# Sample attention: the masks of the selected keys come back from memory repeated for the heads, and GpSimd adds the bias to them

## The chip, the cores and the metric

The kernel runs on one core of one Trainium2 chip. A core has five engines that run their own instruction streams and meet at semaphores: TensorE (PE, matrix products into the eight banks of its accumulator memory), VectorE (DVE), ScalarE (ACT), GpSimd (POOL) and SyncE (SP), and 16 DMA engines that move data for all of them. The metric is the device time of one execution in microseconds (us): the median of repeated runs.

## The reference

The reference is one step of a one-layer decoder for 256 prompt tokens and for 8 samples of 8 new tokens each. The part that the change touches is the sparse attention of the samples: an indexer scores all keys, the best 256 of each query are selected, and the attention runs over these alone, with a bias that depends on the distance.

```python
def sparse_attend(q, k_sel, v_sel, q_pos, sel, rel_bias):
    dist = q_pos[None, :, None] - sel
    valid = dist >= 0
    bias = jnp.moveaxis(rel_bias[t5_bucket(dist)], -1, 2).astype(jnp.float32)
    logits = jnp.einsum('bqhd,bqkhd->bqhk', q, k_sel).astype(jnp.float32) * HEAD_DIM ** -0.5 + bias
    logits = jnp.where(valid[:, :, None, :], logits, -jnp.inf)
    p = jax.nn.softmax(logits, axis=-1)
    return jnp.einsum('bqhk,bqkhd->bqhd', p.astype(v_sel.dtype), v_sel)
...
def dsa_sample(l, q, k_new, v_new, iq, ik_new, iw, cache_k, cache_v, cache_idx_k, page_table, rel_bias, topk):
...
    sel = select_keys(indexer_scores(iq, iw, ik_all), q_pos, past + T, topk)
```

A sample has 16 heads of 64, 8 queries, 1024 past keys in 8 pages of 128 and 8 new keys. The kernel doesn't gather the selected keys: it computes the logits of all keys and adds a mask, 0 for a selected key and -1e30 for another.

## The kernel before

The whole step is one program of stages; a barrier of all engines stands between them. The stages here are dsa_select (scores and selection; VectorE writes the masks of all 64 queries to `nms`, one row of 1088 for each query), dsa_prompt (attention of the prompt, in 16 units) and sample_attention. Beside the attention, TensorE works off the input projection in small portions (`fill`, L362): its weights `w` come in chunks of 2 MB that SP loads (L349).

sample_attention goes through the 8 samples b. One sample's logits are 128 rows (16 heads x 8 queries) by 1024 past keys, in banks 2 and 3, 512 keys each. TensorE's order is logits(0), then for each b: logits(b+1), P(b), O(b).

- logits(b) (L1808): first the new keys' logits (L1802 to L1806). Then 16 turns: a turn transposes a pair of heads of four key pages (L1832) and does one portion of the projection; ScalarE copies the turned keys to `ktr` (L1891). After turns 5, 9 and 13 and at the end stands a group of four products (L1819), each of one pair of heads; two groups fill a bank. Ahead of a bank's first group stands the mask product (L1815): a constant 0/1 matrix `rep` of 64x128 times the 64x512 masks of all queries puts the row of each query of sample b on the rows of its 16 heads.
- P(b) (L1853): nine transposes of the normalized weights `lg`, with projection products between.
- O(b) (L1868): products with the value pages, two pages (a pair) at a time, four pairs; after the first pair stand eight projection products. `vp` holds six pages. So GpSimd, which issues the value loads (L1708), loads a pair as soon as the pair three before it is used up (semaphore `o_pair`): the fourth pair of O(b) is issued after the first pair of O(b), the three of O(b+1) after the second to fourth.

VectorE scales the logits of a bank and adds the bias `bs` in one instruction (L1961), once TensorE has finished that bank and P(b-1) has read `lg`; then it spreads the queries of b+1 (L1930), copies the new keys' logits (L1965; this third count of `lg_done` marks sample b as done), takes the row maximum (L1967), and ScalarE the exponent. The bias comes from memory once, at the start (L1766; 128x1088).

SP loads the key pages of sample b+2 in two halves of four, each when TensorE has turned that half of sample b+1 (counter `ktr_made`), with the projection's chunks between. The order on each engine is the order in which the code is written.

## Time and profile before

| | us |
|---|---|
| median of 3 runs | 2642.75 (2637.7 to 2643.95) |
| span of the profiled execution, first to last instruction | 2644.4 |
| TensorE busy, whole span | 2440.0 (92%) |
| VectorE busy | 693.3 (26%) |
| ScalarE busy | 423.3 (16%) |
| GpSimd busy | 122.2 (5%) |

The profiled execution has no time of its own in the list of runs; its span lies 1.65 above the median of the runs and 0.45 above the slowest. The sample attention runs from 493 to 850 us of that span. The profile is read by stretches: the busy time of each engine in a stretch, the clock that TensorE was granted there (1.00 is 2.4 GHz, 0.50 is 1.2 GHz) and the share of time in which the 16 DMA engines were busy. A view of waits says which engine stood still for whom.

### The profile page before, as it was taken

The numbers are of one execution on the slowest core, as the hardware profiler recorded it, in microseconds if no ns is written. First come the engines' busy times: TensorE is split into PE (matmuls) and PEld (weight loads), VectorE is DVE, ScalarE is ACT, GpSimd is POOL, SyncE is SP. The second block draws the span as 40 slices with busy tenths as digits, with TensorE's granted clock in tenths as the row PEclk, the third lists the DMA queues.
The fourth block names the chain that finished last, engine by engine and source line by source line (L and its number), as shares of the span: only waits on it lengthen the run. The fifth ranks groups of instructions, "written<-read, shape, count | busy, mean of one in ns | idle before, by whom it ended". The sixth has DMA issues, their size and how long they took to land. (4 is left out here: it accounts for less than half of the span.)

```text
span 2644.4 us, 36121 instructions
## 1 busy us (share of the span) xinstructions
PE 2440.0 (92%) x14768; PEld 1341.5 (51%) x14768; DVE 693.3 (26%) x1286; ACT 423.3 (16%) x887; POOL 122.2 (5%) x180
## 2 busy tenths in 40 slices
PE   7999999999997987878997987999999999999996
PEld 4656765655554667665445554344433333333332
DVE  1043902121212454554302122111211111111112
ACT  1021012333332332221012110000000000000001
POOL 0000002101010011210000000000000000000000
PEclk9999999999998899998998968999999999999998
DMA  5622453667775111015332153999999999999995
GB/s 168 193 65 64 127 162 109 234 226 269 275 255 191 57 59 34 7 28 176 122 140 104 56 193 122 419 409 405 404 403 397 382 393 404 389 404 404 404 420 233
DMA packets 198792, 615.12 MB, mean 233 GB/s; under 512 B 37566, under 2 KB 113149, under 8 KB 147501
## 3 DMA queue, kind: packets, MB, share of 16 engines
q1 hardware_dynamic: 186045, 572.68, 56.5%
q0 software_dynamic: 10272, 35.96, 4.2%
q10 hardware_dynamic: 2320, 4.23, 0.5%
q8 instruction: 120, 1.97, 0.3%
q14 instruction: 35, 0.29, 0.0%
HBM read 600.56 MB, written 15.01 MB: 233 GB/s over the span
## 5 line engine op out<-in xcount | busy, mean ns | idle before, releaser
L362 PE MATMUL bank<-ht,w 128*128 128x320 f32 (+1 forms) x1888 | 566.1, 441 | 3.7 <-PEq L1612 2.6
L2640 PE MATMUL bank<-wexp,fr 128*64 128x512 f32 x2048 | 446.7, 594 | 1.5 <-DVE fr L2551 1.5
L362 PEld LDWEIGHTS bank<-ht,w 128*128 128x128 f32 (+1 forms) x1888 | 341.4, 192 | 140.9 <-issue 30.3
L2640 PEld LDWEIGHTS bank<-wexp,fr 128*64 128x64 f32 x2048 | 146.2, 137 | 286.8 <-issue 285.7
L2693 PE MATMUL bank<-wexp,ut 128*64 128x512 f32 x1024 | 223.5, 594 | 11.5 <-ACT ut L2603 11.0
L2558 DVE TENSOR_TENSOR x<-x,bank 128x512 f32<-128x512 f32 x160 | 110.0, 688 | 377.0 <-PE bank L2652 368.9
L2693 PEld LDWEIGHTS bank<-wexp,ut 128*64 128x64 f32 x1024 | 72.0, 137 | 152.7 <-issue 136.5
L2620 PE MATMUL bank<-oh,hn 128*128 128x256 f32 x512 | 129.4, 396 | 7.0 <-DVE oh L2544 5.6
L2652 PE MATMUL bank<-ys,sg 128*128 128x512 f32 x256 | 115.8, 606 | 2.0 <-ACT sg L2593 2.0
L1241 PE MATMUL bank<-work,fr 128*128 128x512 f32 x256 | 116.1, 612 | 0.3 <-PEq L1259 0.3
L2620 PEld LDWEIGHTS bank<-oh,hn 128*128 128x128 f32 x512 | 93.1, 192 | 45.3 <-issue 27.5
L1120 PE MATMUL bank<-work 64*64 64x64 f32 (+1 forms) x944 | 84.4, 240 | 19.3 <-ACT work L895 8.5
L1891 ACT ACTIVATE work<-bank 128x512 f32<-128x512 f32 x128 | 75.8, 597 | 102.1 <-PE bank L1832 101.6
L2603 ACT ACTIVATE ut<-bank 128x512 f32<-128x512 f32 x16 | 9.6, 597 | 498.3 <-PE bank L2683 498.3
L1120 PEld LDWEIGHTS bank<-work 64*64 64x64 f32 x944 | 76.9, 134 | 24.0 <-DVE work L982 10.1
L1121 PE MATMUL bank<-work 64*64 64x64 f32 (+1 forms) x944 | 85.3, 241 | 0.0
L1832 PEld LDWEIGHTS bank<-cm,work 128*128 128x128 f32 x512 | 61.8, 143 | 42.3 <-issue 14.3
L2652 PEld LDWEIGHTS bank<-ys,sg 128*128 128x128 f32 x256 | 47.9, 192 | 69.0 <-issue 66.9
L1241 PEld LDWEIGHTS bank<-work,fr 128*128 128x128 f32 x256 | 49.5, 196 | 62.7 <-issue 62.5
L1832 PE MATMUL bank<-cm,work 128*128 128x128 f32 x512 | 79.6, 279 | 0.5 <-ACT work L1891 0.5
L1121 PEld LDWEIGHTS bank<-work 64*64 64x64 f32 x944 | 76.9, 134 | 0.0
L2551 DVE TENSOR_TENSOR fr<-bank,gx 128x512 f32<-128x512 f32 x64 | 41.2, 686 | 135.6 <-PE bank L2623 135.6
(425 smaller groups left out, 2327.3 us busy)
## 6 DMA issues: line engine op xcount, KB each, us to landing
wexp<-in_w_e SPq DMA_DIRECT2D x384, 1024.0 KB, 12.2
w<-in_w_in SPq DMA_DIRECT2D x29, 2048.0 KB, 8.8
work<-in_cache_k SPq DMA_DIRECT2D x64, 512.0 KB, 5.4
x<-in_cache_v POOLq DMA_DIRECT2D x64, 512.0 KB, 5.7
work<-in_w_out SPq DMA_DIRECT2D x4, 2048.0 KB, 15.6
work<-in_w_out SPq DMA_DIRECT2D x2, 4096.0 KB, 13.1
work<-in_w_cq SPq DMA_DIRECT2D x1, 4096.0 KB, 13.9
ckk<-in_cache_mem_k SPq DMA_DIRECT2D x8, 512.0 KB, 7.7
```

Of the source, the lines that this page charges most:

```text
L362: ins = e.matmul(self.bank[self.bank_no[n]][:width, 0:TOK], self.w[:, c % 2, k, j:j + width], self.ht[:, k, :], start=(k == 0), stop=(k == ...
L1120: e.matmul(half(out, 0), half(lhs, 0), half(rhs, 0), start=True, stop=True)
L1121: return e.matmul(half(out, 1), half(lhs, 1), half(rhs, 1), start=True, stop=True)
L1241: return e.matmul(out[:, :], fr[:, k, t0:t0 + m], w, start=start, stop=stop)
L1832: ins = e.transpose(bank[g % 2][:, n * P:(n + 1) * P], kp[:, 4 * i + n, hp * P:(hp + 1) * P], cw("ident"))
L1891: a.activation(ktr[:, g % 8, :], bank[g % 2][:, :], ACT.Copy).then_inc(ktr_read, 1)
L2551: v.tensor_tensor(xg[buf][:, k:k + 3:2, :], bank[GB[i // 2][i % 2]][:, :].rearrange("p (k s) -> p k s", k=2), S["gx"][:, k:k + 3:2].unsque ...
L2558: v.tensor_tensor(xs, xs, bank[SB[i % 4]][:, :], ALU.add).then_inc(sc_read, 1)
L2620: e.matmul(bank[GB[j][i]][:, QS * y:QS * y + QS], hn[:, t, k * P:(k + 1) * P], oh[:, t, :], start=(t == 0), stop=False)
L2640: ins = e.matmul(half(bank[u // 4], a_), xg[buf][:, kk, P * h + SLOTS * a_:P * h + SLOTS * a_ + SLOTS], w[:, u % RING, a_, DE * k:DE * k + ...
L2652: ins = e.matmul(b[:, :], sg[:, t0:t0 + P], ys[:, CH * c:CH * c + CH], start=True, stop=True)
L2693: ins = e.matmul(half(bank[2 + c], a_), ut[:, f, SLOTS * a_:SLOTS * a_ + SLOTS], w[:, u % RING, a_, CH * c:CH * c + CH], start=(f == 0), s ...
```

## The change

The masks' 1024 past columns are written to memory (`nm_d`) by SP at the start of dsa_prompt. A load brings the eight rows of one sample back, each repeated for the 16 heads, to the 128 partitions of `nms`, which is now allocated for all 128: mask 0 in dsa_prompt, mask b+1 once VectorE has done the logits of sample b. GpSimd adds the bias to it in place, ahead of the last value pair of the sample before (add 0 and add 1 both ahead of pair 3). VectorE then adds the masked bias instead of the bias, and waits for it. The mask products of the past keys are gone from TensorE, and a bank's first key product starts the bank. The small mask product of the new keys (L1802) stays. The diff, cut to its core (what is left out are semaphores, arguments that are passed on, and row ranges of `nms`):

```diff
--- before.py
+++ after.py
@@ build @@
+        nm_d = nc.dram_tensor("nm_d", (SS, PAST), F32, kind="Internal").ap()
...
-                     "pti": al("pti", [1, DB * NPG], I32), "nms": al("nms", [SS, KEYS]), "aos": al("aos", [P, HP, SS]), "ss": al("ss", [P, DB, RWT]), **A}
+                     "pti": al("pti", [1, DB * NPG], I32), "nms": al("nms", [P, KEYS]), "aos": al("aos", [P, HP, SS]), "ss": al("ss", [P, DB, RWT]), **A}
...
@@ dsa_prompt @@
         @block.sync
         def _(sp):
+            sp.dma_start(nm_d, S["nms"][0:SS, 0:PAST]).then_inc(S["s_nm"], 16)
             sp.wait_ge(S["s_rv"], 16 * (3 + DB))
             for n, (qt, hp) in enumerate(units):
...
             pj.load(sp, pj.free_chunks(ATT + FILL_PROMPT // KT))
+            sp.wait_ge(S["s_nm"], 16)
+            load_masks(sp, nm_d, S, 0)
             sp.wait_ge(o_read, len(units))
...
+def load_masks(sp, nm_d, S, b):
+
+    sp.dma_start(S["nms"][:, 0:PAST], bass.AP(nm_d.tensor, PAST * T * b, [[0, NH], [PAST, T], [1, PAST]])).then_inc(S["s_bm"], 16)
...
@@ sample_attention @@
+    bm, s_bm, bm_done = nms[:, 0:PAST], S["s_bm"], sem("a_bias_masked")
...
             for b in range(DB):
+                if b + 1 < DB:
+                    sp.wait_ge(lg_done, 3 * b + 3)
+                    load_masks(sp, nm_d, S, b + 1)
                 if b + 2 < DB:
                     keys(b + 2)
...
         @block.gpsimd
         def _(g):
+            def add_bias(b):
+                if b == 0:
+                    g.wait_ge(s_bs, 16)
+                g.wait_ge(s_bm, 16 * (b + 1))
+                g.tensor_tensor(bm, bm, bs[:, 0:PAST], ALU.add).then_inc(bm_done, 1)
+
             g.wait_ge(S["s_aop"], 16)
             for m in range(DB * NPG // 2):
+                if m == 3:
+                    add_bias(0)
+                if m % 4 == 3 and m // 4 + 1 < DB:
+                    add_bias(m // 4 + 1)
                 if m >= VPN // 2:
                     g.wait_ge(o_pair, m - VPN // 2 + 1)
...
                 def group(x):
                     i, lo = divmod(x, 2)
-                    if lo == 0:
-                        if b:
-                            e.wait_ge(lg_done, 3 * (b - 1) + i + 1)
-                        e.matmul(bank[2 + i][:, :], cdw(cd, "rep")[0:SS, P * b:P * b + P], nms[:, 512 * i:512 * i + 512], start=True, stop=False)
+                    if lo == 0 and b:
+                        e.wait_ge(lg_done, 3 * (b - 1) + i + 1)
                     e.wait_ge(ktr_read, 16 * b + 4 * x + 4)
                     for y in range(4):
                         hp, j = HPS[4 * lo + y], slice(32 * y, 32 * y + 32)
                         ins = e.matmul(bank[2 + i][j, :], qs[:, hp * P + 32 * y:hp * P + 32 * y + 32], ktr[:, 4 * lo + y, :],
-                                       start=False, stop=(lo == 1))
+                                       start=(lo == 0), stop=(lo == 1))
                     ins.then_inc(qk_grp, 1)
...
                 if b:
                     v.wait_ge(pt_made, 3 * b)
+                v.wait_ge(bm_done, b + 1)
                 for i, (c0, c1) in enumerate(cols):
                     v.wait_ge(qk_grp, 4 * b + 2 * i + 2)
-                    v.scalar_tensor_tensor(lg[:, c0:c1], bank[2 + i][:, :], HD ** -0.5, bs[:, c0:c1], ALU.mult, ALU.add).then_inc(lg_done, 1)
+                    v.scalar_tensor_tensor(lg[:, c0:c1], bank[2 + i][:, :], HD ** -0.5, bm[:, c0:c1], ALU.mult, ALU.add).then_inc(lg_done, 1)
```

On TensorE, in logits(1) after turn 5 (`cm` is the identity of the transposes, `work` the key pages or turned keys, `qs` the spread queries, `nms` the masks and `cd` the constant with `rep`), before:

```order
L1832 MATMUL bank<-cm,work 128x128 [waits a_k_taken]
L1832 MATMUL bank<-cm,work 128x128 x3
L362 MATMUL bank<-ht,w 128x320
L1815 MATMUL bank<-nms,cd 128x512 [waits a_logits]
L1819 MATMUL bank<-work,qs 32x512 [waits a_k_taken]
L1819 MATMUL bank<-work,qs 32x512 x3
```

and now:

```order
L1853 MATMUL bank<-cm,work 128x128 [waits a_k_taken]
L1853 MATMUL bank<-cm,work 128x128 x3
L363 MATMUL bank<-ht,w 128x320
L1840 MATMUL bank<-work,qs 32x512 [waits a_k_taken,a_logits]
L1840 MATMUL bank<-work,qs 32x512 x3
```

The mask product is gone, and its wait for VectorE's logits has moved to the first key product of the group.

On SP, behind the second half of the key pages of sample 1, where the load of the key pages of sample 2 follows (`pti` is the page table, read before each page), before:

```order
L1707 TENSOR_LOAD pti
L1707 ISA x2
L1708 ISA
L1708 DMA work<-in_cache_k 128x1024
L1707 TENSOR_LOAD pti [waits a_k_turned]
```

and now:

```order
L1716 TENSOR_LOAD pti
L1716 ISA x2
L1717 ISA
L1717 DMA work<-in_cache_k 128x1024
L1711 DMA nms<-nm_d 128x1x1024 [waits a_logits]
L1716 TENSOR_LOAD pti [waits a_k_turned]
```

The load of mask 1, with its wait for VectorE's logits of sample 0, stands ahead of the wait for the turned keys.

On GpSimd, behind the sixth value page, before:

```order
L1707 TENSOR_LOAD pti
L1707 ISA x2
L1708 ISA
L1708 DMA x<-in_cache_v 128x1024
L1707 TENSOR_LOAD pti [waits a_o_two_pages]
```

and now:

```order
L1716 TENSOR_LOAD pti
L1716 ISA x2
L1717 ISA
L1717 DMA x<-in_cache_v 128x1024
L1806 TENSOR_TENSOR nms<-nms,work 128x1024 [waits sample_mask_in,sample_bias_in]
L1806 TENSOR_TENSOR nms<-nms,work 128x1024 [waits sample_mask_in]
L1716 TENSOR_LOAD pti [waits a_o_two_pages]
```

Adds 0 and 1 stand between the sixth page and the wait for the first pair to be used up; the later adds stand alone at the like places, ahead of pairs 7, 11 and so on.

## Rows read from the trace of the kernel before

**Rows 1.** busy time by stretch; length, busy PE to POOL (counts), clock, DMA share, GB/s

```profile
580.00:620.00 40.00, 38.64 (x269) 23.04 (x268) 12.81 (x31) 13.88 (x29) 4.01 (x8) 1.00 0.63 219
```

**Rows 2.** waits of TensorE, 495 to 840 us: total, times, longest

```profile
PE bank L1868 <- DMA x<-in_cache_v: 11.0, 7, 4.6
```

**Rows 3.** groups by line and shape, 500 to 835: count, busy us, mean ns

```profile
L1815 PE MATMUL bank<-nms,cd 64*128 64x512 f32 x32 | 18.0, 641 | 0.0
```

**Rows 4.** timeline of TensorE (start, length, line): groups with and without mask

```profile
510.96 0.70 PE L362 MATMUL bank<-ht,w 128*128 128x320 f32 x2
511.59 1.12 PE L1815 MATMUL bank<-nms,cd 64*128 64x512 f32 x2
512.65 1.06 PE L1819 MATMUL bank<-work,qs 128*32 128x512 f32 x8
...
517.07 0.70 PE L362 MATMUL bank<-ht,w 128*128 128x320 f32 x2
517.70 1.06 PE L1819 MATMUL bank<-work,qs 128*32 128x512 f32 x8
```

**Rows 5.** GpSimd's groups by line and shape, 300 to 840 us

```profile
L1633 POOL TENSOR_TENSOR work<-work 128x512 f32<-128x512 f32 x8 | 10.1, 1265 | 10.4 <-DMA work<-tp_d 10.4
```

**Rows 6.** timeline of GpSimd: value page loads in O(1) and O(2)

```profile
608.12 0.53 POOL L1708 DMA_DIRECT2D x<-in_cache_v  x1 [32.86 <-issue]
...
619.68 0.53 POOL L1708 DMA_DIRECT2D x<-in_cache_v  x1 [0.92 <-issue]
648.03 0.53 POOL L1708 DMA_DIRECT2D x<-in_cache_v  x1 [27.82 <-issue]
```

**Rows 7.** timeline of VectorE: first bias, first logits, copy of sample 2

```profile
515.94 0.22 DVE L1934 SCALAR_TENSOR_TENSOR work<-bank,work 128x64 f32<-128x64 f32 x1 [22.44 <-DMA work<-bs_d]
518.84 0.69 DVE L1961 SCALAR_TENSOR_TENSOR work<-bank,work 128x512 f32<-128x512 f32 x1 [2.67 <-PE bank L1819]
...
606.00 0.20 DVE L1965 COPY work<-work 128x64 f32<-128x64 f32 x1
```

**Rows 8.** busy time by stretch, O(1): the DMA gap and the pair

```profile
607.25:609.00 1.75, 1.75 (x8) 1.27 (x7) 0.26 (x1) 0.00 (x0) 0.53 (x1) 1.00 0.00 0
609.00:612.00 3.00, 3.00 (x23) 1.76 (x25) 0.00 (x0) 0.00 (x0) 0.53 (x1) 1.00 0.84 274
```

**Rows 9.** busy time by stretch: key pages, and the final gain's load

```profile
604.00:606.25 2.25, 2.25 (x16) 1.34 (x18) 1.80 (x6) 0.27 (x1) 0.00 (x0) 1.00 1.00 401
...
2626.00:2631.50 5.50, 0.00 (x0) 0.00 (x0) 0.00 (x0) 5.44 (x8) 0.00 (x0) 0.59 0.90 284
```

**Rows 10.** timeline of TensorE: fourth value pairs, then P(1) and P(2)

```profile
570.41 1.93 PE L1868 MATMUL bank<-x,work 128*32 128x256 f32 x16 [3.71 <-DMA x<-in_cache_v]
...
599.83 0.66 PE L1853 MATMUL bank<-cm,work 128*128 128x128 f32 x4
...
613.96 1.07 PE L1868 MATMUL bank<-x,work 128*32 128x256 f32 x16 [0.71 <-DMA x<-in_cache_v]
...
639.74 0.66 PE L1853 MATMUL bank<-cm,work 128*128 128x128 f32 x4
```

**Rows 11.** waits of 2.06 and 3.71 us: TensorE's row, the stretches behind

```profile
424.08 0.44 PE L1659 MATMUL bank<-cm,work 128*128 128x128 f32 x2 [2.06 <-POOL work L1602]
...
425.40:428.40 3.00, 3.00 (x12) 1.52 (x11) 0.33 (x2) 0.49 (x2) 1.30 (x2) 0.50 0.07 20
...
569.00:579.00 10.00, 8.09 (x55) 4.66 (x56) 2.65 (x9) 3.41 (x10) 2.11 (x4) 0.50 0.89 307
```

**Rows 12.** first normalizing of the prompt, timelines of GpSimd and TensorE

```profile
402.28 0.61 POOL L1602 TENSOR_TENSOR work<-work,sm 128x256 f32<-128x256 f32 x1 [1.49 <-DVE sm L1702]
...
404.11 0.38 PE L1659 MATMUL bank<-cm,work 128*128 128x128 f32 x2
```

**Rows 13.** DMA queues in O(0), 556 to 575: packets, MB, share

```profile
q1 hardware_dynamic: 2440, 3.44, 55.1%
q0 software_dynamic: 837, 3.09, 45.1%
```

More of the change, by code:

```diff
@@ L165, in build @@
             A = {"xf": xf, "wf": wf, "x1": x1, "s_rv": sems.lasting("bias_rows_out"), "s_aop": sems.lasting("prompt_attention_out"),
-                 "s_lora": sems.lasting("lora_in"), "s_memx": sems.lasting("mem_in"), "s_wm": [sems.lasting(f"wmem{i}_in") for i in range(2)],
+                 "s_nm": sems.lasting("sample_mask_out"), "s_bm": sems.lasting("sample_mask_in"), "s_lora": sems.lasting("lora_in"), "s_memx": sems.lasting("mem_in"), "s_wm": [sems.lasting(f"wmem{i}_in") for i in range(2)],
                  "s_wlow": [sems.lasting(f"wmix{i}_low_in") for i in range(2)], "s_whigh": [sems.lasting(f"wmix{i}_high_in") for i in range(2)],
@@ L182, in build @@
                 sems.next_stage()
-                dsa_prompt(ph, I, O, pj, tp_d, ao_d, S)
+                dsa_prompt(ph, I, O, pj, tp_d, ao_d, nm_d, S)
                 sems.next_stage()
-                sample_attention(ph, I, O, C, pj, bs_d, ao_d, S)
+                sample_attention(ph, I, O, C, pj, bs_d, nm_d, ao_d, S)
                 sems.next_stage()
@@ L1551, in _ @@
                 top_turn(v, d, r, sc[:, :], turns, m8, TOPK_S, KEYS, SS)
-            top_mask(v, d, sc[:, :], m8, turns[0:SS, 0, :], turns[0:SS, 1, :], cum[0:SS, :], one[0:SS, 0:1].to_broadcast([SS, KEYS]), need, TOPK_S, nms[:, :], SS)
-            d(v.tensor_tensor(nms[:, PAST:], nms[:, PAST:], cdw(cd, "cns")[0:SS, :], ALU.min))
+            top_mask(v, d, sc[:, :], m8, turns[0:SS, 0, :], turns[0:SS, 1, :], cum[0:SS, :], one[0:SS, 0:1].to_broadcast([SS, KEYS]), need, TOPK_S, nms[0:SS, :], SS)
+            d(v.tensor_tensor(nms[0:SS, PAST:], nms[0:SS, PAST:], cdw(cd, "cns")[0:SS, :], ALU.min))
 def top_turns(topk):
@@ L1581, in top_mask, with dsa_prompt @@
         d(v.tensor_scalar(out, gt, -1.0, -NEG, ALU.add, ALU.mult))
-def dsa_prompt(ph, I, O, pj, tp_d, ao_d, S):
+def dsa_prompt(ph, I, O, pj, tp_d, ao_d, nm_d, S):
     nc, pool_dma_sem, sem, bank, cm, cw, pcol, prm, fr, retire = ph
@@ L1711, with sample_attention @@
 KEY_COLS = [(0, 512), (512, 1024), (1024, KEYS)]
-def sample_attention(ph, I, O, C, pj, bs_d, ao_d, S):
+def sample_attention(ph, I, O, C, pj, bs_d, nm_d, ao_d, S):
     nc, pool_dma_sem, sem, bank, cm, cw, pcol, prm, fr, retire = ph
@@ L1801, in new_logits @@
                     e.wait_ge(new_kept, b)
-                e.matmul(bank[5][:, 0:SS], cdw(cd, "rep")[0:SS, P * b:P * b + P], nms[:, PAST:], start=True, stop=False)
+                e.matmul(bank[5][:, 0:SS], cdw(cd, "rep")[0:SS, P * b:P * b + P], nms[0:SS, PAST:], start=True, stop=False)
                 for y, hp in enumerate(HPS):
```

## The prediction

> **What bounds the kernel now.** I read the busy shares of a stretch first. In the sample attention TensorE is busy 38.64 of 40 us, at the full 2.4 GHz level, while the 16 DMA engines are busy 63% [rows 1]. So TensorE sets the pace there, and an instruction taken off it shortens the stage unless something else becomes late. The list of waits says what is nearly late: TensorE's one large wait between 495 and 840 us is for value pages, 11.0 us in 7 waits [rows 2]. One is in O(0) (3.71 us), the longest 4.6 us, in O(6); the other five are in O(1) to O(5) and share 11.0 - 3.7 - 4.6 = 2.7 us, 0.5 each (0.71 in O(1)) [rows 2, 10]. These loads have no slack: whatever delays them by a microsecond costs TensorE a microsecond. The change takes work off TensorE and puts new transfers just ahead of these loads.
>
> **Mask products removed.** There are 16 (two for each sample b), each recorded as two passes, 32 records of 641 ns [rows 3]. Records overlap, so I take the start-to-start time: the product starts at 511.59 and the group behind it at 512.65, 1.06 us. The lead-in from the projection products ahead is the same with a mask (510.96 to 511.59, 0.63) and without one (517.07 to 517.70, 0.63), so nothing comes back there [rows 4]. All 16 read 1.05 or 1.06 in that view and lie in stretches at full clock, and none covers a wait: the groups without a mask follow their products at the same pace. Gain: 16 x 1.05 = 16.8 us. Making the first key product of a bank the one that starts it, and reading the masked bias instead of the bias on VectorE (same shape), cost nothing.
>
> **The adds on GpSimd.** Eight adds of 128x1024. The nearest row is 1265 ns for 128x512 [rows 5], so at most 2.53 us each. For b of 1 and up the add stands behind the last page load of O(b-2) (the one of 619.68 in O(1)) and ahead of the pair that GpSimd issues only in O(b-1); between them GpSimd idles 27.82 us [rows 6]. The mask must be there by then: its load is issued in the same O, some 13 us before 619.68 [rows 6, 7]. VectorE wants the sum after the next P, which starts at 639.74 [rows 10]: some 17 us spare. Cost zero; without that cover it would be 2.53 us per sample. Only the first add is tight. It waits for the bias, which lands at 515.94 (VectorE's first use), and ends by 515.94 + 2.53 = 518.5; VectorE wants it at 518.84, less the 1.06 us that TensorE gained: 517.8 [rows 7]. VectorE loses 0.7 us there. Behind it on VectorE stand the second bank's logits, the query spread and the row maximum, which wait for TensorE's later key products anyway. Cost zero, 0.7 if not covered.
>
> **The waits on SP.** SP now waits for VectorE's last logits of sample b before the mask of b+1, with the key pages of b+2 queued behind. Those wait for the eighth turn of logits(b+1), which TensorE does later in any case. Cost zero. In the prompt stage the masks are written to memory (256 KB) ahead of the first two bias loads: at 401 GB/s [rows 9] 0.65 us. The chain of these loads has cover: GpSimd ends the first normalizing at 402.28 + 0.61 = 402.89 and TensorE takes it at 404.11 [rows 12], 1.2 us spare. Cost zero, 0.65 if that cover is gone. The first mask is loaded behind the last weight chunk of that stage, with nothing urgent after it.
>
> **The mask loads, the term that decides.** Each brings 128 rows of 4 KB, 512 KB, the size of one key page. Masks 0 and 1 come where no value pages are awaited. Mask 2 comes in O(0), masks 3 to 7 in O(1) to O(5), each released by VectorE's copy at the start of O (606.00 + 0.20 in O(1)) [rows 7], while GpSimd issues the critical pair from 608.12 [rows 6]. Is there room? In O(1) the DMA engines move nothing from 607.25 to 609.00, and the pair's data flow after that [rows 8]. So 1.75 us are free. What the mask needs: 512 KB at the 401 GB/s of the key pages is 1.31 us; at the 284 GB/s of the final gain's load, also one row sent to all partitions, 1.85 us [rows 9]. But the last key pages ahead of it end about 1.05 us later against O: the interval between the weight chunk ahead of them and their own issue loses one mask product, and the DMA engines are full up to there [rows 9]. So of 1.75 us about 0.7 stay, against 1.3 to 1.85 needed. Bounds per O: 0 (the mask fits in, or its bytes flow beside the pair's) and 1.85 (it stands wholly in front). Overlap is 0.6 to 1.15; the pair alone reaches only 0.84 of the engines' time in 609 to 612 [rows 8], so it pays less than the overlap. I take 0.5, nearest to the idle gap. Five times: 2.5 us, bounds 0 and 9.3.
>
> In O(0) there is no gap. A weight chunk, key pages and value pages share the engines; SP's queue takes 55.1% of their time and GpSimd's 45.1% [rows 13]. If the mask's 1.31 us go in front, the wait of 3.71 grows by that; if the two queues share by halves, by nothing. I take 0.6.
>
> The Trainium skill ("DMA: Bandwidth & Descriptors", section "Issuing engines are not separate DMA queues") says that DMAs of all issuing engines run on the same 16 DMA engines and interleave with each other. By that rule the longer SP queue in O(0) would cost the value pair nothing, and the sum below would be 14.3 us and the time 2628.4. The trace agrees with the sharing, 55.1% to 45.1%; it does not show what one more transfer in the longer queue does.
>
> **Sum.** 16.8 - 2.5 - 0.6 = 13.7 us off the profiled span of 2644.4: 2630.7. The median of the runs, 2642.75, is 1.65 below that span; kept, this gives **2629.0 us**. What follows the stage is released by TensorE's counters and moves up with it. With the bounds: all hidden 16.8 gives 2626; everything in front (9.3 + 1.85) gives 16.8 - 11.1 = 5.7, or 2637.
>
> **Rival 1: the masks delay the pairs more.** The broadcast stands in front, 1.2 to 1.85 us in each O, without a change of clock. For it: the gap is nearly used up, and 284 GB/s is the only row of such a load. Against: two queues share. Savings 2 to 8 us, 2635 to 2641, at the middle 2637.
>
> **Rival 2, slower: the longer waits cost the clock.** In O(0) after the 3.71 us wait the granted clock is 0.50, the 1.2 GHz level, for 569 to 579; in the prompt stage a wait of 2.06 us was followed by 0.50 too [rows 11]. From the last value pages to the next P takes 599.83 - 570.41 = 29.42 us in O(0) and 639.74 - 613.96 = 25.78 in O(1) [rows 10]: the slow clock costs 3.64. If O(1) to O(5) each wait 1.5 us more (from 0.5 to some 2) and lose the clock: 5 x (1.5 + 3.64) + 0.6 = 26.3, less 16.8: 9.5 us slower, 2652. It decides from a pair that lands about 1.5 us later. For it: rival 1's own numbers reach that. Against: with a wait of 0.71 in it, 580 to 620 has the clock at 1.00 [rows 1, 10], and my estimate of the delay is a third of it.
>
> **Rival 3: it does nothing.** If the DMA engines were the true limit of the stage, the removed products would return as waits for pages: 2643. Against: the engines are 63% busy [rows 1]; 1.3 to 1.85 us more in each 40, in a period that shrinks by 5%, make about 70%.
>
> **How the numbers follow.** Forecast (saving 9 to 17 us, 2626 to 2634): 0.66. Rival 1 (2635 to 2641): 0.13. Rival 2 (some 2652): 0.11. Rival 3 (2640 to 2645): 0.07. More than the products (a page wait of O(0) or O(6) shrinks with them, below 2626): 0.03. A measurement of this kernel can tell about 0.3%, 8 us, from no change, so faster means below 2634.8. Forecast and the last case are faster, with a tenth of rival 1: 0.70; most of rival 1 and rival 3 are within: 0.20; rival 2: 0.10. The range runs from 2623 (the bound of 2626 less 3 us, half the spread of the runs shown) to 2641, the slow end of rival 1: it leaves out rival 2 and most of rival 3, 0.17.
>
> **What would show it.** Right: no mask product on TensorE; the period of a middle sample (O to O) falls by about 1.6 us from 2.1 gained; the waits for value pages in O(1) to O(5) rise from 0.5 to about 1.0 us each at a clock of 1.00; GpSimd's adds take 2 to 2.5 us and nobody waits for them but the first. Wrong: waits near 2 us in O(1) to O(5), or a clock of 0.50 behind them; a mask load that lands later than some 5 us after its issue; VectorE waiting for GpSimd's adds; the first P of the prompt stage waiting for its normalizing.

## The result, and the profile after

The changed kernel took 2649.11 us (median of 20 runs, 2642.41 to 2656.99), the kernel before 2642.25 (20 runs, 2637.08 to 2647.03): ratio 1.0025, 95% interval 1.0017 to 1.0034. The change makes the kernel a little slower, by 6.9 us between the medians. The forecast of 2629.0 and its range, 2623 to 2641, were too low; what happened is rival 2, in a milder form, and a loss outside the stage that no case had foreseen.

The profiled execution of after spans 2655.3 us, 10.9 more than that of before (2644.4). Read from instruction to instruction in the two timelines, the 10.9 lie so:

| stretch | before | after | difference |
|---|---|---|---|
| start to the last product of the prompt's attention | 488.9 | 487.0 | -1.9 |
| from there to the end of the sample attention | 360.3 | 366.3 | +6.0 |
| from there to the first expert product | 781.7 | 782.3 | +0.6 |
| first expert product to the end (the tail) | 1013.5 | 1019.7 | +6.2 |

**The stage.** The waits of TensorE in after, 490 to 850 us (engine, line waited at, releaser: total, times, longest). L1889 is the product of O, L1868 before:

```profile
PE bank L1889 <- DMA x<-in_cache_v: 20.8, 7, 5.8
```

Before it read 11.0 in 7 waits [rows 2]. The timeline of TensorE in after shows the places: the fourth value pairs of O(0), O(1) and O(2) (L1889), each followed by the first row of the next P (L1874).

```profile
566.41 1.94 PE L1889 MATMUL bank<-x,work 128*32 128x256 f32 x16 [5.75 <-DMA x<-in_cache_v]
...
594.57 0.66 PE L1874 MATMUL bank<-cm,work 128*128 128x128 f32 x4
...
610.73 1.88 PE L1889 MATMUL bank<-x,work 128*32 128x256 f32 x16 [2.75 <-DMA x<-in_cache_v]
...
637.21 0.66 PE L1874 MATMUL bank<-cm,work 128*128 128x128 f32 x4
...
651.91 1.07 PE L1889 MATMUL bank<-x,work 128*32 128x256 f32 x16 [1.28 <-DMA x<-in_cache_v]
...
675.59 0.66 PE L1874 MATMUL bank<-cm,work 128*128 128x128 f32 x4
```

The wait in brackets was 0.71 in O(1) before, now 2.75. Read in the same way, O(0) to O(5) wait 5.75, 2.75, 1.28, 2.41, 2.22 and 2.91 us, against 3.71, 0.71, 0.72, 0.49, 0.35 and 0.50 before [rows 10 for two of them]: 10.8 us more. From the pair to the next P it takes 637.21 - 610.73 = 26.48 us in O(1) and 675.59 - 651.91 = 23.68 in O(2). The busy times of the 8 us behind four of these waits (columns as in [rows 1]; the clock is the third number from the end) say why:

```profile
567.00:575.00 8.00, 7.50 (x55) 4.30 (x48) 2.68 (x7) 3.40 (x10) 3.43 (x3) 0.50 0.92 345
611.00:619.00 8.00, 7.50 (x59) 4.30 (x51) 2.20 (x3) 3.71 (x10) 4.14 (x5) 0.58 0.86 323
652.00:660.00 8.00, 7.50 (x74) 5.09 (x75) 3.74 (x5) 4.76 (x12) 5.29 (x6) 1.00 0.84 285
692.00:700.00 8.00, 7.52 (x57) 4.84 (x48) 3.80 (x9) 3.42 (x9) 4.17 (x5) 0.57 0.90 313
```

The granted clock is 0.58 behind the wait of 2.75 (most of the stretch at 1.2 GHz), 1.00 behind the one of 1.28. Before, all five middle samples had 1.00 there; the first of them, behind O(1):

```profile
614.00:622.00 8.00, 7.50 (x74) 5.12 (x75) 1.18 (x3) 5.04 (x13) 2.80 (x6) 1.00 0.78 265
```

In after O(1), O(3), O(4) and O(5) lose it; each pays 26.5 - 23.7 = 2.8 us. So the stage's +6.0 is made of: products -16.8, waits of O(0) to O(5) +10.8, four lost clocks +11.4 (26.48, 26.53, 26.48 and 26.62 less 23.68 each). These three give +5.4; O(6) (3.44 us of wait for 4.56) and O(0) (0.8 more of slow clock) give and take the rest.

The times of after spread over 14.6 us (before 10). Its slower executions have the lower mean clock over the whole span (0.952 at 2656.99 us, 0.958 at 2642.41), which fits with a different number of samples losing the clock; only one of the 20 has a trace, so this isn't shown. The profiled span of after lies 6.2 above the median of its runs, that of before 2.2: it is one of the longer executions, and so the 10.9 above are more than the 6.9 of the medians.

**What else the change did.** GpSimd's adds (line, count, min/median/max in ns) and the engine that waited for them:

```profile
L1806 POOL TENSOR_TENSOR nms<-nms,work x8: 2357/2368/2373, 514.7 to 780.4; 128x1024 f32<-128x1024 f32 x8
...
  DVE work L1983: 2.2, 1
```

One wait, at the first logits (2.2 us, where the prediction had 0.7), and none later. DMA issues of after (count, KB each, median us from issue to landing); value pages had 5.7 before:

```profile
x<-in_cache_v POOLq DMA_DIRECT2D x64, 512.0 KB, 6.0
...
nms<-nm_d SPq DMA_DIRECT2D x8, 512.0 KB, 7.5
```

**The tail.** Behind the first expert product, the waits of TensorE in after (L2662 and L2652 stand in the experts' loop; L2652 was L2630 and L2662 was L2640):

```profile
PE bank L2662 <- issue: 4.9, 2, 2.5
PE bank L2652 <- issue: 4.0, 2, 2.1
```

and the same view of before:

```profile
PE bank L2630 <- issue: 4.4, 2, 2.2
```

"issue" is time in which TensorE waited for nothing that the profile shows. The sample attention is written out, but this loop is one that the chip runs: TensorE goes three times through the same code of four pairs of experts (two calls of `step`), then jumps back.

```python
with eng.Fori(0, QUADS // 2 - 1) as i:
    step(r, 2 * i + 1, 1, False, False)
    step(r, 2 * i + 2, 0, False, False)
```

Its branch (L2532 before, L2554 after) on TensorE's sequencer; times in ns, min/median/max. Before and then after:

```profile
L2532 PEldq COMPARE_BRANCH  x3: 83/6345/6382, 1992.6 to 2499.2; - x3
```

```profile
L2554 PEldq COMPARE_BRANCH  x3: 83/6065/6260, 1997.3 to 2510.7; - x3
```

The two jumps back take some 6 us each, the way out of the loop 0.08. TensorE still has products in hand when the jump begins, and stands still at its end: L2630 and L2652 are the first products of a pass. In after a second wait follows, at L2662, in both passes that begin with a jump. A pair of experts in the loop takes 62.6 us in both kernels, but for the two that begin at a jump: 66.3 and 64.8 before, 68.8 and 69.1 after. Of the 6.2 us 4.5 are these waits (8.9 for 4.4); most of the rest goes with the clock, which in the 8 us behind is 0.79 in both passes of after, and 0.80 and 1.00 before. The change doesn't touch this loop.

### The profile page after: what moved, and what is told of

Read it like the earlier page. It is cut to its first block and busy times, and to the rows that moved or that the text cites. A ratio compares the mean times of both kernels' runs of the same rounds, so it can differ in the third digit from the quotient of the medians.

```text
span 2655.3 us, 36095 instructions
## 1 busy us (share of the span) xinstructions
PE 2439.2 (92%) x14736; PEld 1350.1 (51%) x14736; DVE 700.9 (26%) x1286; ACT 423.7 (16%) x887; POOL 141.5 (5%) x188
## 5 line engine op out<-in xcount | busy, mean ns | idle before, releaser
L2662 PE MATMUL bank<-wexp,fr 128*64 128x512 f32 x2048 | 449.4, 597 | 6.4 <-issue 4.9
L2662 PEld LDWEIGHTS bank<-wexp,fr 128*64 128x64 f32 x2048 | 146.6, 138 | 293.9 <-issue 292.9
L1912 ACT ACTIVATE work<-bank 128x512 f32<-128x512 f32 x128 | 76.2, 597 | 93.5 <-PE bank L1853 93.0
```

Source lines behind the costliest of these rows:

```text
L1912: a.activation(ktr[:, g % 8, :], bank[g % 2][:, :], ACT.Copy).then_inc(ktr_read, 1)
L2662: ins = e.matmul(half(bank[u // 4], a_), xg[buf][:, kk, P * h + SLOTS * a_:P * h + SLOTS * a_ + SLOTS], w[:, u % RING, a_, DE * k:DE * k + ...
```

## The experiments

The theory from this profile: the mask loads delay the value pair that O waits for, the longer wait costs TensorE's clock, and the two together eat the products' gain. Rivals: the longer waits come from the shorter period itself, from the bytes, or from the pattern of the load; and the clock is lost because of the traffic, not the wait. The tail has its own theory: the place of the loop's code in TensorE's program. "Stage" and "tail" are the second and fourth row of the table above.

**1. No mask loads after the first (e1_no_loads).**

```diff
-                if b + 1 < DB:
-                    sp.wait_ge(lg_done, 3 * b + 3)
-                    load_masks(sp, nm_d, S, b + 1)
...
-                if m % 4 == 3 and m // 4 + 1 < DB:
-                    add_bias(m // 4 + 1)
```

> The changed kernel without the mask loads and adds of samples 1 to 7 (all samples use the masked bias of sample 0; the outputs of the samples change). Theory A, the mask load that stands in O just ahead of the fourth value pair delays that pair, and the longer wait costs the clock: without the loads the waits for value pages in O(1) to O(5) fall from 2.3 us each to 0.5 to 1.0, the clock there is 1.00, and the time is 16 us below the kernel before, some 2626. Theory B, the removed products themselves bring the key pages nearer to O: the waits stay above 1.5 us, some of the five lose the clock, and the time stays within 5 us of the kernel before.

2631.88 us, ratio 0.9952 (0.9934 to 0.9969). Stage 345.1; waits in O(1) to O(5) 0.66 to 0.94, clock 1.00 behind all five. The loads are the cause in the stage. The tail stayed at 1019.8.

**2. The products back (e2_products_back).**

```diff
+                        e.matmul(bank[2 + i][:, :], cdw(cd, "rep")[0:SS, P * b:P * b + P], vts[:, 512 * i:512 * i + 512], start=True, stop=False)
...
-                                       start=(lo == 0), stop=(lo == 1))
+                                       start=False, stop=(lo == 1))
```

> The changed kernel with its loads and adds and with the 16 products put back on TensorE (on other 64 rows, so the logits and the outputs of the samples change). Theory A: the loads still delay the pairs; the waits in O(1) to O(5) are 1.3 to 2.3 us, some of them lose the clock, and the time is 6 to 20 us above the kernel before, 2648 to 2662. Theory B: with the products the key pages are out of the way again, the waits are 0.5 us as in the kernel before, and the time is its time.

2650.38, ratio 1.003 (1.0018 to 1.0043). Stage 373.6. With 1.05 us more before each O the same loads brought waits of 0.90, 0.97, 0.83, 2.00 and 1.94 in O(1) to O(5), and the clock fell in the last two alone. So the microsecond by which the key pages come nearer is part of the cause, but not all. The tail went back to 1012.9, though the stage was longer.

**3. The mask load later (e3_late).** It waits until the next sample's first keys are turned; in O(1) to O(5) it is issued some 15 us after O began (612.80 against 597.42 in O(1)).

```diff
                     sp.wait_ge(lg_done, 3 * b + 3)
+                    sp.wait_ge(ktr_made, 16 * (b + 1) + 4)
                     load_masks(sp, nm_d, S, b + 1)
```

> The changed kernel with the load of mask b+1 moved from the start of O(b-1) to behind the fourth turn of logits(b+1), where no pair that TensorE waits for is in flight. Theory A: the waits in O(1) to O(5) fall to 0.5 to 1.0 us, the clock stays at 1.00 there, GpSimd's adds still have 20 us to spare, and the time is 14 to 16 us below the kernel before, some 2627. Theory B (the removed products move the key pages): no gain from the move, as the changed kernel, some 2649. Theory C (half a megabyte more per sample costs time wherever it stands): between the two, 2640 or above.

2634.11, ratio 0.9967 (0.9955 to 0.998). Stage 343.7, tail 1020.0, clock 1.00 behind the waits of O(1) to O(5). The fourth pairs of O(1) and O(2) in its timeline:

```profile
605.90 1.07 PE L1890 MATMUL bank<-x,work 128*32 128x256 f32 x16 [1.04 <-DMA x<-in_cache_v]
...
643.85 1.07 PE L1890 MATMUL bank<-x,work 128*32 128x256 f32 x16 [0.86 <-DMA x<-in_cache_v]
```

The period is 37.95 us (before, 653.88 - 613.96 = 39.92 for the same two). The same bytes in the same sample cost nothing in another place; the stage's 16.6 us are the products.

**4. Another source (e4_distinct).** The load stays in place and brings one page of the key cache, 128 different rows, in place of the mask.

```diff
-    sp.dma_start(S["nms"][:, 0:PAST], bass.AP(nm_d.tensor, PAST * T * b, [[0, NH], [PAST, T], [1, PAST]])).then_inc(S["s_bm"], 16)
+    sp.dma_start(S["nms"][:, 0:PAST], S["page"]).then_inc(S["s_bm"], 16)
```

> The changed kernel with the mask loads at the same place and of the same size, but of 128 different rows (a page of the key cache) instead of 8 rows repeated 16 times; the masks and so the outputs of the samples change. In the trace of the changed kernel the DMA engines are full from 603 to 608 us but move only 210 to 260 GB/s. Theory A1, it is the 512 KB in that place: waits in O(1) to O(5) stay near 2 us, the time is as the changed kernel, some 2649. Theory A2, it is the repeated rows, which take the DMA engines twice the time of other rows: the waits fall to 1.3 us or less, the clock stays at 1.00, and the time is some 2630.

2633.79, ratio 0.9966 (0.9953 to 0.9978). Stage 346.1, waits 0.75 to 1.29, clock kept, landing in 5.7 us (median) in place of 7.5. Neither the place nor the bytes alone explain the delay. I took the repetition for the cause; run 5 says otherwise.

**5. Sixteen copies, no repetition (e13_copies).**

```diff
-        nm_d = nc.dram_tensor("nm_d", (SS, PAST), F32, kind="Internal").ap()
+        nm_d = nc.dram_tensor("nm_d", (NH, SS, PAST), F32, kind="Internal").ap()
...
+                sp.dma_start(nm_d[n], S["nms"][0:SS, 0:PAST]).then_inc(S["s_nm"], 16)
...
-    sp.dma_start(S["nms"][:, 0:PAST], bass.AP(nm_d.tensor, PAST * T * b, [[0, NH], [PAST, T], [1, PAST]])).then_inc(S["s_bm"], 16)
+    sp.dma_start(S["nms"][:, 0:PAST], bass.AP(nm_d.tensor, PAST * T * b, [[PAST * SS, NH], [PAST, T], [1, PAST]])).then_inc(S["s_bm"], 16)
```

> The changed kernel, but the prompt stage writes the masks 16 times (once in each of its 16 units, behind that unit's bias load), one copy for each head, and every mask load reads 128 distinct rows of these copies, 512 KB as before, in the same place of SP's queue. Theory (the repeated reading of 8 rows makes the load slow, not its size or place): the mask flows at about 400 GB/s as key pages do and not at 213 to 260, waits in O(1) to O(5) of 0.7 to 1.3 us with the clock at 1.00 behind them, stage about 346 us as in e4_distinct, tail unchanged at 1015 to 1020, time about 2634; the prompt stage may become some us longer by the 3.75 MB more that it writes. Rival (reading the internal mask tensor in memory is slow however its rows are chosen): waits of 2 us and more, clock lost, 2649.

2651.64, ratio 1.0026 (1.0008 to 1.0044). Stage 367.6, waits 1.18 to 3.21, clock lost in four of five, landing 7.7. As slow as the change, with no row read twice. The theory that repetition is what counts fell; open were the internal tensor and the pieces, 32 KB each and 256 KB apart.

**6. Copies in one piece (e15_one_piece), and 7. the key cache, repeated (e16_repeated_page).**

```diff
-        nm_d = nc.dram_tensor("nm_d", (NH, SS, PAST), F32, kind="Internal").ap()
+        nm_d = nc.dram_tensor("nm_d", (DB, NH, T, PAST), F32, kind="Internal").ap()
...
+    sp.dma_start(S["nms"][:, 0:PAST], nm_d[b].rearrange("h t k -> (h t) k")).then_inc(S["s_bm"], 16)
```

> e13_copies, but the copies are laid out so that the 128 rows of a sample lie in one piece of 512 KB in the internal tensor. Theory A (it is the pattern: repeated rows, or pieces 256 KB apart, are read slowly; one piece is not): as e4_distinct, waits in O(1) to O(5) of 0.7 to 1.3 us, clock 1.00, stage about 346, time about 2634. Theory B (the internal tensor is read slowly whatever the pattern): as e13_copies, waits of 2 to 3 us, stage 366, time 2650.

2632.05, ratio 0.995 (0.9933 to 0.9966). Stage 346.1; waits 0.87 to 1.29, landing 5.4. So the internal tensor isn't slow as such: with a sample's rows in one piece its load delays nothing more than the key cache's page did.

```diff
-    sp.dma_start(S["nms"][:, 0:PAST], bass.AP(nm_d.tensor, PAST * T * b, [[0, NH], [PAST, T], [1, PAST]])).then_inc(S["s_bm"], 16)
+    sp.dma_start(S["nms"][:, 0:PAST], bass.AP(S["page"].tensor, 0, [[0, NH], [PAST, T], [1, PAST]])).then_inc(S["s_bm"], 16)
```

> The changed kernel with its mask loads reading the first 8 rows of one page of the key cache, each 16 times, in place of the mask (so the masks that the logits get are wrong numbers; size, place and pattern of the load are those of the change). Theory A (pattern): slow as in the change, waits of 2 to 3 us, stage 366, time 2649. Theory B (internal tensor): fast as e4_distinct, stage 346, time 2634.

2648.76, ratio 1.0021 (1.0008 to 1.0034). Waits 1.13 to 3.00, clock lost in three of five, landing 7.5. Stage 359.7: in the profiled execution two samples kept the clock, more than expected, but the median is that of the change. The pattern decides, not the tensor. The busy times of the 2.5 us that begin 2.0 us after the mask's issue in O(1) show it (the last two numbers are the DMA engines' busy share and GB/s). After, and then e13_copies, e16_repeated_page and e15_one_piece:

```profile
602.95:605.45 2.50, 2.50 (x11) 1.74 (x10) 0.00 (x0) 0.00 (x0) 1.00 (x2) 1.00 1.06 233
```

```profile
603.23:605.73 2.50, 2.50 (x11) 1.74 (x10) 0.00 (x0) 0.00 (x0) 0.99 (x2) 1.00 0.99 234
```

```profile
599.82:602.32 2.50, 2.50 (x11) 1.75 (x10) 0.00 (x0) 0.00 (x0) 0.99 (x2) 1.00 1.00 239
```

```profile
601.22:603.72 2.50, 2.50 (x11) 1.74 (x10) 0.00 (x0) 0.00 (x0) 1.01 (x2) 1.00 0.88 321
```

The engines are full in the first three and move 233 to 239 GB/s; in the last they move 321 and have room. Per queue in the same stretch (packets, MB, share of the 16 engines; q1 carries the mask and what is left of the key pages, q0 the value pages), after and then e15_one_piece:

```profile
q1 hardware_dynamic: 117, 0.41, 75.0%
q0 software_dynamic: 40, 0.16, 29.8%
```

```profile
q1 hardware_dynamic: 134, 0.45, 46.4%
q0 software_dynamic: 85, 0.35, 41.3%
```

0.41 MB took 0.75 x 2.5 = 1.88 us of all engines, so the mask's 0.52 MB take some 2.4 us; in one piece 0.46 x 2.5 / 0.45 x 0.52 = 1.3. And the value pages got 0.35 MB through beside it, not 0.16. The same working gives 2.1 us for e13_copies (0.48 MB, 76.2%) and e16_repeated_page (0.42 MB, 68.5%), and 1.3 for e4_distinct (0.40 MB, 40.9%; 265 GB/s with the engines 0.79 busy). These are estimates, since q1 carries the last key pages too.

**8. Half a mask (e17_half).**

```diff
+    n = PAST // 2 if b else PAST
-    sp.dma_start(S["nms"][:, 0:PAST], bass.AP(nm_d.tensor, PAST * T * b, [[0, NH], [PAST, T], [1, PAST]])).then_inc(S["s_bm"], 16)
+    sp.dma_start(S["nms"][:, 0:n], bass.AP(nm_d.tensor, PAST * T * b, [[0, NH], [PAST, T], [1, n]])).then_inc(S["s_bm"], 16)
```

> The changed kernel, but the loads of masks 1 to 7 bring only the first 512 of 1024 columns (256 KB, the other columns keep what stands there, so the masked bias of these is wrong). Theory (the delay goes with the bytes, at some 220 GB/s: 2.4 us for a whole mask, 1.2 for half): waits in O(1) to O(5) of 1.0 to 1.5 us in place of 2.2, clock kept in at least three of the five, stage 350 to 355, time 2633 to 2639. Rival (a fixed cost of one more load ahead of the pair): waits and clock as in the change, stage 364 to 366, time 2648.

2632.86, ratio 0.9957 (0.9943 to 0.9971). Stage 344.1, waits 0.63 to 1.01, clock kept in all five. The delay goes with the bytes and more than in proportion: half of them (some 1.2 us) fit into the room that there is, as e1 had 0.66 to 0.94 without any. In the mean of O(1) to O(5) the wait is 0.77 without loads (e1), 0.88 with half a mask, 1.04 with a mask in one piece (e15) and 2.31 in after. Set against engine times of 1.2, 1.3 and 2.4 us, the pair pays what goes beyond about one microsecond.

**9. The wait without the traffic (e8_held).** The kernel before; GpSimd does an add on idle rows ahead of the fourth pair.

```diff
+                if m % 4 == 3 and m // 4 < 6:
+                    g.tensor_tensor(idle, idle, idle, ALU.add).then_inc(held, 1)
+                    g.wait_ge(held, m // 4 + 2)
```

> The kernel before, with its mask products and without any mask load, but GpSimd does an add of 120x1024 on idle rows of the mask tile ahead of the fourth value pair of O(0) to O(5), so that the pair is issued about 2.4 us later. No byte more is moved. Theory (the wait itself, whatever makes it, costs TensorE's clock): the waits for value pages grow by up to 2.4 us, to 6.1 in O(0) and about 2.9 in O(1) to O(5), the granted clock in the 8 us behind falls from 1.00 to about 0.5 in O(1) to O(5), and the stage grows by 6 x 2.4 us for the waits and 5 x 3.6 us for the clock, 32 us: about 2674. Rival (the clock was lost because the mask's transfers came, not because of the wait): the clock stays at 1.00 and the stage grows by 14 us only: about 2657.

2667.41, ratio 1.01 (1.0083 to 1.0116). Stage 385.0, 24.7 more. O(1) in its timeline, and the 8 us behind:

```profile
612.86 1.07 PE L1875 MATMUL bank<-x,work 128*32 128x256 f32 x16 [2.80 <-DMA x<-in_cache_v]
...
641.48 0.66 PE L1860 MATMUL bank<-cm,work 128*128 128x128 f32 x4
```

```profile
613.00:621.00 8.00, 7.52 (x57) 4.58 (x52) 1.18 (x3) 3.75 (x10) 1.85 (x4) 0.57 0.89 331
```

641.48 - 612.86 = 28.62 us to the next P, 2.84 more than the 25.78 of before. No byte was added, the waits of O(1) to O(5) rose to 2.3 to 2.8, and the clock fell to 0.50 to 0.62 behind all five. So a longer wait costs the clock without any added traffic. Behind the late pair the traffic is denser than before (0.89 and 331 GB/s for 0.78 and 265), but dense traffic alone doesn't take the clock: in the experts' loop of before the engines are full at a clock of 1.00 (the row below), and in the prompt the clock fell with the engines 7% busy [rows 11].

```profile
2253.16:2261.16 8.00, 8.00 (x39) 2.93 (x41) 1.92 (x2) 0.44 (x1) 0.00 (x0) 1.00 1.02 420
```

Less than the 32 us expected, since a lost clock costs 2.8 to 3.0 and not 3.6 in four of five (4.5 in O(4)), and O(0) did not move (3.73): there the pair is late for another reason than its issue.

**10. The projection products dealt out anew in the change (e5_fill).**

```diff
-    FILL_TURN, FILL_P, FILL_O, FILL_START, FILL_END = 1, 3, 8, 24, 16
+    FILL_TURN, FILL_P, FILL_O, FILL_START, FILL_END = 1, 2, 11, 24, 16
```

> The changed kernel, mask load where it was, with the projection products that fill TensorE's idle time dealt out anew: one fewer behind each pair of P, three more (11 in place of 8) in each O. The same products in all. Theory (what hurts is the wait of TensorE, and it can be filled): three products of about 0.55 us stand in O ahead of the late pair, the waits in O(1) to O(5) fall from 2.2 (mean) to about 0.7, the clock behind them stays at 1.00, and the stage falls by about 5 x (1.5 + 3.6), 25 us at the most; one fewer behind P may bring a wait there, so 5 to 25: 2624 to 2644, at the middle 2632. Rival (the pair is as late against whatever stands there, since the DMA engines are behind): the waits stay at 2 us and more, the clock is lost as in the changed kernel, and the time stays at 2649.

2644.55, ratio 1.0003 (0.9987 to 1.0019). Stage 356.1. The rival holds for O(1) to O(5): waits 2.41, 0.91, 2.35, 2.88 and 2.72 with 1.6 us more work in front of them. O began that much earlier, and the pair landed no earlier: it stands behind key pages and mask. O(0) and O(6) gave the 10 us: waits 2.05 and 1.89 (for 5.75 and 3.44), clock 1.00 behind O(6). The 10 us are between two profiled executions, of which that of after was a long one; the medians differ by 4.6.

**11 to 14. The tail: padding ahead of the loop.** One-column products into a bank that nobody reads, at the end of the sample attention: 16 in e3_late (e9_late_pad), 16 in the kernel before (e10_before_pad), 16 in the change (e12_after_pad), 8 in e3_late (e14_late_pad8).

```diff
+            for _ in range(16):
+                e.matmul(bank[2][:, 0:1], cdw(cd, "rep")[0:SS, 0:P], nms[0:SS, PAST:PAST + 1], start=True, stop=True)
```

> The version with the late mask load (e3_late), with 16 one-column products added at the end of the sample attention. They write a bank that nobody reads and cost about 16 x 0.03 us there; behind them TensorE's program has as many matmuls in front of the experts loop as the kernel before. Theory (the place of the loop's code in TensorE's program sets how long two of its iterations wait for instructions): the stretch from the first expert product to the end, 1020.0 us in e3_late, comes back to about 1013.5, the two long iterations from 69.6 and 68.7 to about 66.3 and 64.8, and the time falls from 2634 to about 2628. Rival (the tail is longer for another reason, such as the phase at which the loop is entered): the tail stays at 1020 and the time at 2634. In both the sample attention takes 343 to 345 us from the end of the prompt stage.

2624.05, ratio 0.993 (0.9913 to 0.9948). Tail 1013.0 in place of 1020.0, stage 343.2 (343.7 in e3_late). The two long pairs took 64.5 and 66.4 us.

> The kernel before with the same 16 one-column products at the end of the sample attention, into a bank that nobody reads. Theory (place of the code): the loop's code now stands 16 matmuls further on, so the two long iterations (66.3 and 64.8 us) change by some us either way and the tail leaves 1013.5; the stage stays at 360 to 361 us. Time anywhere from 2638 to 2650, with the difference to the kernel before lying in the tail. Rival (phase or something else): the tail stays at 1013.5 and the time at 2642 to 2644.

2644.73, ratio 1.0006 (0.9994 to 1.0018). Tail 1012.9: 16 more there changed nothing, against the theory's forecast. A shift does not always cost; that it can is shown by e9_late_pad and the next two.

> The changed kernel, with nothing but 16 one-column products added at the end of the sample attention, into a bank that nobody reads (the padding of e9_late_pad). Theory (place of the code): tail from 1019.7 back to about 1013, stage unchanged at about 366 us, time 2649 - 6.5 = 2642.5, no difference to the kernel before. Rival (the tail's gain in e9_late_pad came with the late load only): tail 1019 to 1020, time 2649.

2642.65, ratio 1.0 (0.9981 to 1.0018). Tail 1011.1. The stage of the profiled execution is 359.5 for 366.3, since it lost the clock in two middle samples, not four; the tail's 8.6 are apart from that. So with the code back in its place the change is level with the kernel before.

> e9_late_pad with 8 in place of 16 one-column products. If the time lost in the experts loop grows evenly with the distance that TensorE's code is moved, the tail is about 1016.5 and the time 2627 to 2629. If it is a matter of which matmul of an iteration stands at a boundary, the tail is at either level, 1013 (2624) or 1020 (2632 to 2634). The stage is 343 to 344 us in both.

2640.66, ratio 0.9982 (0.9971 to 0.9993). Neither: tail 1026.6, worse than with none. Its row in TensorE's timeline:

```profile
1988.10 0.99 PE L2655 MATMUL bank<-cm,og 128*128 128x128 f32 x3 [8.62 <-issue]
```

The wait runs from 1979.48 to 1988.10. The list of DMA queues for 1979.2 to 1979.6 (packets, MB, share of 16 engines) has a queue of a kind of its own, and again for 1985.6 to 1986.0:

```profile
q8 instruction: 1, 0.02, 16.8%
...
q8 instruction: 1, 0.02, 17.0%
```

Between 1976 and 1990 this queue has no other packet. In after the packets start at about 2000.9 and 2006.9, and TensorE waits from 2001.63 to 2003.51 and from 2006.85 to 2009.27; before they lie at 1996.4 and 2002.6, with one wait, 1996.91 to 1999.10. So each of these waits begins within a microsecond of a transfer of instructions, ends 2.4 to 2.7 us after the start of one, and not each transfer brings a wait. All of them stand at a jump back of the loop or 3 to 5 us into the pass behind it.

The traces of all 18 kernels agree. With the loop at the place of before or 16 matmuls further on (eight kernels), there are two waits, 3.9 to 4.4 us together, and a tail of 1009 to 1014. With the loop 16 matmuls nearer (nine), there are four, 5.4 to 9.3 us, and a tail of 1016 to 1020; e4_distinct and e17_half are at the low end (1015.6 and 1016.4), with the TensorE program of after. The eighteenth, e14_late_pad8, lies between these places and has two waits of 16.0 us. So the place sets how many waits there are, and their length still differs between profiles with the same TensorE program. That TensorE waits for just these transfers is what the times suggest; it isn't shown.

**15. Late, padded and dealt out anew (e11_late_pad_fill), and 16. the kernel before, dealt out anew (e7_before_fill).** The edits are those of runs 3, 10 and 11; run 16 has that of 10 alone.

> e9_late_pad with the projection products dealt out as in e5_fill (one fewer behind each pair of P, three more in O). Theory (with the mask out of the way the awaited pair is issued at the start of O and lands after a fixed time, so that 1.6 us more work in O is cover): the waits of O(1) to O(5) go (0.5 to 0.9 each, 3.3 us), those of O(0) and O(6) shrink by 1.6 us each, and O(6) may win back its clock (up to 3.6): stage 334 to 337 us, time 2614 to 2618, the fastest of all. Rival (as in e5_fill, the pair lands the later the earlier O begins, since key pages are still flowing): waits as in e9_late_pad, stage 343, time 2624.

2611.17, ratio 0.9871 (0.985 to 0.9893): 1.3% faster than the kernel before, the fastest of all. Stage 331.9, tail 1013.2. What is left of waits for value pages (O(0) and O(6), 1.9 us each):

```profile
PE bank L1890 <- DMA x<-in_cache_v: 3.8, 2, 1.9
```

> The kernel before with the projection products dealt out as in e11_late_pad_fill (one fewer behind each pair of P, three more in O), nothing else. Theory (the new dealing gains by itself what it gained there, 11.3 us of the stage: waits of O(1) to O(5), 1.6 us each of O(0) and O(6), the clock in O(6)): stage about 349, time about 2631. Rival (it needs the shorter period without mask products): stage 355 to 360, time 2638 to 2643. If the theory holds, the change with its load moved is worth 2631 - 2611 = 20 us beside it.

2632.51, ratio 0.9947 (0.9929 to 0.9964). Stage 351.4, 8.9 less than before; O(6) keeps a wait of 1.74 and a clock of 0.58. So of the 33 us (2643.84 to 2611.17) some 12 are the new dealing, and 21 are what the change is worth with its load moved and the code back in its place.

## Why the prediction was wrong, point by point

**Mask products removed: right.** 16.8 us were taken; e3_late, with waits and clocks as before, has a stage shorter by 16.6. The period fell by 1.97 us in it, near the 2.1 gained.

**Adds, waits on SP, write in the prompt: right.** 2.37 us an add (bound 2.53), hidden but for VectorE's 2.2 us at the first (forecast 0.7); P(0) starts 6.0 us earlier than before (547.24 against 553.27), as prompt (1.9) and four products (4.2) give, so this wait reached nobody. TensorE's waits for the prompt's normalizing stayed at 6.2 us (before 6.4).

**The mask loads: the step that failed.** I took 1.31 to 1.85 us for the load and half of the overlap for its cost, 0.5 in each of O(1) to O(5). Measured: 2.04, 0.56, 1.92, 1.87 and 2.41, 8.8 in place of 2.5; O(0) +2.04 in place of 0.6. Two things were wrong. The size: these rows take some 2.4 us of all DMA engines, not 1.31, and the row that I had set aside as less near, the gain's load at 284 GB/s [rows 9], was the better guide, and still too kind. And the sharing: about 1 us was free (e1_no_loads against e17_half, e15_one_piece and after), some 1.4 of 2.4 overlap, and the pair paid all of it (1.54 more than in e1_no_loads): with the engines full the value pages got 0.16 MB through in 2.5 us, not 0.35. My own upper bound of 9.3 was nearly reached (8.8), and that of 1.85 in O(0) was passed (2.04); what I should have taken was the bound and not the middle.

The rule on sharing that I had quoted from the Trainium skill ("DMA: Bandwidth & Descriptors", section "Issuing engines are not separate DMA queues") says that the transfers interleave, and I read it as if the awaited pair would then lose nothing. e15_one_piece agrees with the rule (two queues side by side, 321 GB/s); the repeated rows show that to interleave doesn't help when the engines themselves are full. On the pattern the Trainium skill ("DMA: Bandwidth & Descriptors", section "Latency and other measured facts") has a row that I passed over: with the partitions' rows 4 or 8 MiB apart a copy between memories ran at half pace, with 512 KiB at nearly full pace, and it supposes, without proof, that streams in step meet in the same memory channel. It has no figure for less than 512 KiB; read on from there, the 256 KB of e13_copies should have cost next to nothing. Here, in loads of 4 KB rows into the core's own memory, they did cost (234 GB/s against 321), and the measurement decides. Its supposition would fit rows repeated at a distance of zero (233 GB/s). No run here shows the channels, so why these patterns are slow stays open.

**The clock: the mechanism was seen, its chance was not.** Rival 2 asked for waits of 2 us in O(1) to O(5); four of five had them. Its price was put at 3.64 each, from O(0); it is 2.8 in the middle samples of after (over all runs mostly 2.8 to 3.1, twice 1.5, and 4.3 to 4.5 where the clock was 0.50 for all of the 8 us). The rival's losses were 26.3 us in sum; measured 10.8 + 11.4 = 22.2. My bound of the loads (9.3, that is 1.85 each on top of 0.5) already reached the waits that the rival asks for, so 0.11 was too small a chance: forecast and rival hung on one unknown, the load's duration, and the point that decides lay inside its bounds. In the profiles of all runs the clock behind the fourth pair of O(1) to O(5) was 1.00 after waits of up to 1.89 us (one exception, 0.79 behind 0.98 in e15_one_piece) and lower after those of 1.94 and more. Outside these samples the border isn't as clean: 0.62 behind 1.90 in O(0) of e11_late_pad_fill, 0.58 behind 1.74 in O(6) of e7_before_fill, but 1.00 behind 1.89 and 1.92 in O(6) of e5_fill and e11_late_pad_fill.

**"What follows the stage moves up with it": wrong by 6.2 us.** The experts' loop is the same code, 16 matmuls nearer to the start, and TensorE waits four times at its jumps back and shortly behind them, in place of twice. Nothing in the trace of before says how much a shift costs; that such waits exist there ("issue", 4.4 us) did stand in its list of waits, and the prediction left them out.

**The miss in numbers.** The forecast span was 2630.7, the profiled one 2655.3. Of the 24.6 us the loads' delay is 7.7 (10.8 less the 3.1 that I had counted), the clock 11.4, the tail 6.2; the rest, prompt and O(6) among it, is -0.7. Between the forecast and the median of the runs it is 20.1 us; the profiled execution is the longest of the 20.

**Rivals 1 and 3.** Rival 1 had the delay right in the mean (1.2 to 1.85; measured 1.76, from 0.56 to 2.41) and left out the clock. Rival 3 fell: without the delay the stage gains 16.6 us.

## What to carry to other kernels

A load's cost is its pattern: before a transfer is put in front of one that the slowest engine awaits, ask for its time in full stretches of the DMA engines, take the whole overlap, and move it behind the awaited one if there is a place (15 us later it cost nothing here). Where the upper bound of a wait is as long as one that the trace shows with a lost clock behind it, count both together: the longer wait and the clock are one case, not two. And compare the parts that the change did not touch too: where the chip runs a loop over long code, a shift of that code by a few instructions moved some 7 us here.

## What the hardware showed

- 128 rows of 4 KB from one piece of 512 KB: 1.3 us of all DMA engines; the same amount as 8 rows read 16 times, or as 16 pieces of 32 KB at 256 KB from each other: full engines at 233 to 239 GB/s, some 2.1 to 2.4 us. The place of the tensor, internal or key cache, made no difference.
- A wait of 2.3 to 2.8 us of TensorE, made by a held GpSimd without a byte more of traffic, was followed by the 1.2 GHz level in all five samples (granted clock 0.50 to 0.62 in the 8 us behind), at 2.8 to 3.0 us each for four of them and 4.5 for one.
- At the two jumps back of an unchanged loop the branch takes 5.9 to 6.8 us on TensorE's sequencer in all 18 traces, 0.08 at the way out. TensorE's waits there are together 4.1 us with 16 short matmuls added ahead of the loop, 16.0 with 8, and 9.3 with none ("issue", e9_late_pad, e14_late_pad8, e3_late); transfers of a queue of instructions, one packet of 16 KB each, lie at these waits.
